# ScalarE makes 28 of the 128 gated one-hot rows of each round

**Trace summary.** One profiled execution on the slowest core, in us unless ns is written; L12 is line 12 of the kernel. 1 busy time (PEld: TensorE's weight loads), 2 busy tenths in 40 slices (PEclk: granted clock), 3 DMA queues, 4 the chain that ended last, 5 costly groups with the idle time before them and its releaser, 6 DMA issues. The chain is left out here.

```text
span 3838.0 us, 39960 instructions
## 1 busy us (share of the span) xinstructions
PE 3654.0 (95%) x13726; PEld 2084.1 (54%) x13726; DVE 2597.6 (68%) x6024; ACT 699.3 (18%) x1575; POOL 1635.7 (43%) x1498
## 2 busy tenths in 40 slices
PE   5888989999999999999989899899999999999997
PEld 3456776655555555554455567665555555555543
DVE  7784879977667667677624748899777555565444
ACT  1152366300000000000013425661000000000000
POOL 0210155466566544444402003554877564444330
PEclk9989999999999999999999999999999999999999
DMA  6323045799999999999830122558999999899774
GB/s 270 104 90 116 19 141 149 253 368 389 381 369 377 379 376 371 376 375 361 347 125 2 68 105 73 148 152 299 407 410 410 379 346 368 341 357 356 293 299 156
DMA packets 365049, 1026.96 MB, mean 268 GB/s; under 512 B 30352, under 2 KB 132016, under 8 KB 364208
## 3 DMA queue, kind: packets, MB, share of 16 engines
q0 software_dynamic: 147456, 536.94, 36.5%
q1 hardware_dynamic: 118352, 436.07, 29.7%
q10 hardware_dynamic: 99040, 51.40, 4.9%
HBM read 965.07 MB, written 59.22 MB: 267 GB/s over the span
## 5 line engine op out<-in xcount | busy, mean ns | idle before, releaser
L1860 PE MATMUL ps<-colsT,arena 128*128 128x384 f32 x4096 | 1370.1, 489 | 4.3 <-DMA arena<-in_peer_ut 4.3
L1860 PEld LDWEIGHTS ps<-colsT,arena 128*128 128x128 f32 x4096 | 780.6, 191 | 585.9 <-issue 104.1
L1896 PE MATMUL ps<-arena 128*128 128x512 f32 x1536 | 676.5, 592 | 0.0
L1388 POOL DMA_INDIRECT proj<-in_peer_u,eidx x336 | 476.5, 1418 | 240.3 <-DVE modbc L1573 106.0
L1388 POOL DMA_INDIRECT proj<-in_peer_v,eidx x335 | 359.9, 1074 | 316.4 <-DVE colsT L1584 217.2
L1896 PEld LDWEIGHTS ps<-arena 128*128 128x128 f32 x1536 | 291.8, 190 | 345.2 <-issue 317.6
L1374 POOL TENSOR_SCALAR x<-iota,modbc 128x128 f32<-128x128 f32 x192 | 145.3, 772 | 692.2 <-ACT modbc L1699 550.2
L1573 DVE CUSTOM_DVE_ANT_0 proj<-proj,rows 128x1024 f32<-128x1024 f32 x336 | 399.6, 1223 | 57.7 <-DMA proj<-in_peer_u,eidx 55.7
L1584 DVE SCALAR_TENSOR_TENSOR colsT<-proj,modbc,colsT 128x1024 f32<-128x1024 f32 x330 | 409.6, 1286 | 14.2 <-DMA proj<-in_peer_v,eidx 14.1
L1388 POOL DMA_INDIRECT modbc<-in_peer_v,eidx x177 | 200.4, 1132 | 325.8 <-DVE colsT L1584 259.7
L1896 PE MATMUL ps<-arena,rows 128*128 128x512 f32 x768 | 337.8, 592 | 0.0
(11 more groups left out here) (293 smaller groups left out, 3736.8 us busy)
## 6 DMA issues: line engine op xcount, KB each, us to landing
arena<-in_peer_ut SPq DMA_DIRECT2D x256, 512.0 KB, 6.8
arena<-in_peer_v SPq DMA_DIRECT2D x256, 512.0 KB, 6.7
gmat_d<-arena ACTq DMA_DIRECT2D x24, 2048.0 KB, 10.1
arena<-gmat_d SPq DMA_DIRECT2D x64, 768.0 KB, 9.0
proj<-in_w_adaT SPq DMA_DIRECT2D x51, 512.0 KB, 9.3
modbc<-in_w_adaT SPq DMA_DIRECT2D x19, 512.0 KB, 9.0
rows<-in_w_adaT SPq DMA_DIRECT2D x18, 512.0 KB, 3.5
arena<-in_w_in SPq DMA_DIRECT2D x2, 4224.0 KB, 16.3
```

The source lines that it names most:

```text
L1388: pool.indirect_dma_start(ring[slots[at]], None, tab, bass.IndirectOffsetOnAxis(ap=eidx[:, b * SLOTS + q:b * SLOTS + q + 1], axis=0)).then ...
L1860: mm = pe.matmul(ps[:, 2 + j % 2, 0:ND], utab[:, j % UR, k], hT[:, k, NG:T], start=(k == 0), stop=(k == KT - 1))
L1896: mm = pe.matmul(ps[:, Y_BANKS[2 * d + c2], :], wT[j % CR][:, d * P:(d + 1) * P], vtab[:, j % VR, c2 * 512:(c2 + 1) * 512], start=(j == 0) ...
```

**Starting point.**

| | value |
|---|---|
| median time | 3838.21 us |
| profiled execution | 3839.85 us, span 3838.0 us, mean granted clock 0.983 |
| TensorE busy, whole span | 3654.0 us (95%) |
| VectorE busy, whole span | 2597.6 us (68%) |
| ScalarE busy, whole span | 699.3 us (18%) |
| GpSimd busy, whole span | 1635.7 us (43%) |
| 600 to 700 us, in the rounds of the first layer: busy TensorE / VectorE / ScalarE / GpSimd | 91.61 / 91.15 / 64.46 / 59.33 us |
| 760 to 800 us, behind them: the same | 40.00 / 38.31 / 5.33 / 26.93 us |
| VectorE's gated rows (L1535) | 768 instructions, 212.9 us |
| VectorE's wait for the exponentials (L1467 for L1683), 450 to 760 us | 13.6 us in 3 waits |

**Task.**

```python
s = jnp.einsum('nhpd,hpkd->nhpk', q, subkeys)
sv, si = lax.top_k(s, PEER_TOPK)
...
experts = jnp.take_along_axis(cand_idx, top_pos, axis=-1)
gates = jax.nn.softmax(top_v, axis=-1)
...
act = jax.nn.gelu(jnp.einsum('td,tkd->tk', xb, u[eb]), approximate=False)
return jnp.einsum('tk,tkd->td', gb * act, v[eb])
```

**Patch.** In every step but the first of a round, the rows of the last four tokens (one quad) are made by ScalarE: |iota - j| into the ring row, and then relu(gate - gate x that), which is the gate where the index matches and 0 elsewhere. The negated gates of those 28 tokens are copied at the start of a round. ScalarE makes the rows for step s + 1 behind its evictions and row marks of step s and ahead of its gelu. TensorE waits for them by a semaphore of their own.

```diff
-                    for t in range(16 * step, 16 * step + 16):
+                    for t in range(16 * step, 16 * step + (16 if step == 0 else 12)):
...
-                        act.wait_ge(b_made, (d - 1) * P)
+                        act.wait_ge(b_made, (d - 1) * V_TOK)
...
+                    late = ps[:, 0, 2 * P:3 * P].rearrange("p (s t) -> p s t", t=16)[:, 1:, 12:16]
+                    act.activation(less_g[d % 2].rearrange("p (s t) -> p s t", t=4), late, ACT.Copy, scale=-1.0).then_inc(act_less, 1)
+
+                def gated_rows(d, step):
+                    if step == 0:
+                        act.wait_ge(act_less, d + 1)
+                    for i in range(4):
+                        t = 16 * step + 28 + i
+                        row = bring[:, t % B_TOK]
+                        if i == 0:
+                            act.wait_ge(g_mm, (d * P + t - B_TOK) // 4 + 1)
+                        c.done(act.activation(row, iota128[:, :], ACT.Abs, scale=-1.0, bias=ijgT[:, d % 2, 1, t:t + 1]))
+                    c.wait()
+                    for i in range(4):
+                        t = 16 * step + 28 + i
+                        row = bring[:, t % B_TOK]
+                        m = 4 * step + i
+                        act.activation(row, row, ACT.Relu, scale=less_g[d % 2][:, m:m + 1],
+                                       bias=ijgT[:, d % 2, 2, t:t + 1]).then_inc(act_rows, 1)
...
                         spread(k - 1, 4 * step)
                         spread(k - 1, 4 * step + 2)
+                        if step < G_STEPS - 1:
+                            gated_rows(k - 1, step)
                         filler_out(k, step)
...
-                        pe.wait_ge(b_made, 4 * n + 4)
+                        s, late = q // 4, q % 4 == 3 and q > 3
+                        if late:
+                            pe.wait_ge(act_rows, d * S_TOK + 4 * s)
+                        else:
+                            pe.wait_ge(b_made, d * V_TOK + 4 * (q + 1) - 4 * max(0, s - 1))
```

More of the change, by code:

```diff
@@ L174, in build @@
     tr_mm, tr_out, a_made, b_made = sem("tr_mm"), sem("tr_out"), sem("a_made"), sem("b_made")
-    p_made = sem("p_made")
+    p_made, act_rows, act_less = sem("p_made"), sem("act_rows"), sem("act_less")
     g_mm, g_out, g_sent = sem("g_mm"), sem("g_out"), [sem("g_sent0"), sem("g_sent1")]
@@ L1221, in build @@
         ijgT = region(modbc, 2 * D, 2, 3, P)
+        less_g = [region(small, 64 + 32 * q, 28) for q in range(2)]
         dots = region(modbc, 6 * D, len(GB), SLOTS)
@@ L1247, in build @@
         Y_BANKS = (0, 1, 4, 5, 6, 7)
+        V_TOK, S_TOK = P - 4 * (P // 16 - 1), 4 * (P // 16 - 1)
         ROUNDS = [("u", 0), ("u", 1), ("v", 0), ("v", 1)]
```

**Estimate beforehand.** TensorE was taken as the bound in the gate-matrix rounds. About 11 us (filled) and 8 us (unfilled steps) made 15 to 20 per layer, 30 to 40 in two, less some given back: 3868 us, 8 in 10 between 3843 and 3888.

**After the run.** Run time went up by 1.1%.

The kernel after the change took 3882.35 us (median of 4 runs, 3879.78 to 3885.6), against 3841.78 us of the kernel before in the same comparison. The ratio is 1.0107, with a 95% interval of 1.0094 to 1.0119: about 41 us slower. The profiled execution has a span of 3878.0 us, 40.0 us more than before.

A forecast was written before the change was run, and what follows sets the result against it.

The forecast's parts named there:

- VectorE's relief: Gate-matrix rounds: 168 of 768 rows leave VectorE, about 45 us in all, none of it a wait of TensorE.
- The strongest way to the other side: Rounds: VectorE paces them through ring and routing, so waits go, about 3822 us; faster by over 0.3% given 0.08.
- most of the cost lies in steps with a filler: Some 15 of 21 changed steps per layer: ScalarE overdrawn by 0.7 to 0.9 us each, about 11 us.
- each unfilled step costs 2.65 us: Three steps per layer without filler: TensorE already waits for ScalarE's evictions, so all 2.65 us count, about 8 us.
- the unfilled step of the first round: First round of a layer: one of three steps without filler, each taken to cost the whole 2.65 us.
- a freer GpSimd: Rounds: GpSimd's rows waited beside VectorE's long index operations, which move; some time comes back, no size given.
- the score copies may add some: The step with the scores in a round: may add some cost, no size given.

**Why the prediction was right in direction and range, and wrong in where the time goes.**

**The main cause.** The change costs 41 us because ScalarE, which takes its work in order, now makes rows for 2.9 us ahead of evictions that TensorE waits for, and because TensorE's matmuls behind such a wait often run at the lower clock (14.9 us more of busy time with the same matmuls). Most of it falls in four places per layer: the last two quads (groups of four tokens) of step 1 and of step 4, in the second and the third round. Ahead of step 1 TensorE has no filler, that is, no other matmuls to do meanwhile. Ahead of step 4 it has one, but there ScalarE also makes copies of scores, for 1.9 us. With those four given back to VectorE and the other 17 left on ScalarE, the kernel took 3848.27 us, 4 us over before (3844.21). With only those four on ScalarE it took 3873.3 us, 29 us over. With ScalarE's work added and its rows used by nobody it took 3882.88 us, 39 us over.

**That VectorE's relief would not count: right.** The argument was that TensorE waits for ScalarE, GpSimd and the indices, and never for VectorE. VectorE's busy time fell by 44.6 us. Without those rows and without ScalarE's new work the kernel took 3835.59 us, 0.18% less: of 46 us, 7 came through, and in the first layer that gain arose from matmuls at the higher clock behind a wait for GpSimd's rows, which the forecast had not named. VectorE was busy for nine tenths of the rounds and still not their pace, since it can't run further ahead than the ring of 16 tokens; with the relief alone its wait for TensorE grew from 12.0 to 30.3 us in the first layer, where some 23 us of work were gone. With ScalarE's new work in place the relief gave nothing: the first layer's rounds lose 19.6 us with it and 19.6 us without it. The strongest way to the other side, in which VectorE paces the rounds and the kernel takes 3822 us, did not happen, and these runs show why.

**That most of the cost lies in steps with a filler: wrong.** I had ScalarE overdrawn by 0.7 to 0.9 us in each of some 15 filled steps per layer, about 11 us. (The program has 13 with expert products and four with query products.) I compared ScalarE's idle time in such a step (1.29 and 0.4 us) with its new work of 2.65 us and took the difference for TensorE's loss. Two things were wrong with that. I took the time before the gelu from a step in which ScalarE had least of it, and left out a third idle stretch. In the kernel before, 0.30 us stand before the second eviction too, and 1.86 us before the next gelu:

```profile
699.95 0.60 ACT L1723 ACTIVATE arena<-ps 128x512 f32<-128x512 f32 x1 [0.40 <-PE ps L1887]
700.85 0.60 ACT L1723 ACTIVATE arena<-ps 128x512 f32<-128x512 f32 x1 [0.30 <-PE ps L1887]
...
707.92 0.49 ACT L1689 ACTIVATE rows<-ps 128x384 f32<-128x384 f32 x1 [1.86 <-PE ps L1860]
```

And what ScalarE is behind is not yet TensorE's loss. After the change two consecutive filled steps of the third round start 8.86 us apart on TensorE, as before (8.85), and the next at 9.22. ScalarE's own work for such a step went from 678.41 to 687.68 us, 9.27 us; so it falls behind by 0.4 us a step, and the third quad's wait stays at 0.25 us because the eviction has some slack first. In the second round TensorE was behind by 7.17 us at the end of step 1 and by 7.52 us at the start of step 4: 0.35 us for two filled steps where this term had 1.4 to 1.8. In the first round four steps have query products as fillers, which take 7.07 us instead of 5.33; those cost nothing at all. All filled steps of the first layer but step 4 of the second and third round cost about 4.6 us: 1.9, 1.3 and 1.4 us in the three rounds.

**That each unfilled step costs 2.65 us: right mechanism, size too small.** For step 1 of the second and third round, which has no filler ahead of it, it was 4.5 and 4.3 us. In the second round 2.84 us of that are longer waits and 1.63 us are slower matmuls, after a wait of 3.61 us and at a granted clock of 0.55. TensorE's clock is the term that I had left out. The longer waits are 0.2 us above what I had, which the relus account for: four take 1.65 us where I had 1.28. One took 482 ns, against 386 ns for an absolute value of the same shape. The relus read their scale from memory beside the bias, the absolute values only the bias. The Trainium skill says that each operand of that kind adds about 93 ns ("ScalarE: Activation LUTs", What ACT_TABLE_LOAD costs); the 96 ns here agree, though the two also differ in function and no run separates that.

**That the unfilled step of the first round costs as much: wrong.** TensorE waited there for GpSimd's rows before, 2.99 us, at the same moment. Now it waits for ScalarE for 3.61 us and GpSimd's rows are ready meanwhile, so the two waits overlap and the place costs 0.4 us (1.93 us behind after it, 1.54 before it). The same holds for the last step of the second round, where 3.27 us for GpSimd became 2.44 us for ScalarE and the kernel won back 2 us. The forecast had expected something back from a freer GpSimd, but GpSimd isn't faster: its four rows beside VectorE's long index operations took 6.56 us there, and 6.80 before.

**That the score copies may add some: the term that was not sized.** Step 4 cost 4.1 and 4.0 us in the second and third round, as much as the unfilled step. It does have a filler of 5.33 us, but ScalarE has rows (2.9 us), score copies (1.91 us) and the gelu to do ahead of the eviction. In step 4 of the first round, with such copies too, TensorE's fillers are query products and scores, some 9 us, and the wait there is 0.92 us as before.

**The sum.** The forecast of 15 to 20 us per layer was met by 19.7 us in the first layer, and the forecast time of 3868 us, 30 us over before, by 41 us over. Per layer it was 11 from filled steps and 8 from three unfilled ones. In the first layer it is 8.8 from two unfilled steps, 8.1 from two steps with score copies, about 4.6 from the other filled steps, and 1.8 us won back elsewhere. That the sum came out so near was luck: a term that was too large stood in for one that was nearly left out, and the slower matmuls, left out of it, for the third unfilled step, which cost almost nothing.

**What to carry to other kernels.**

In this kernel an engine that is lightly loaded (ScalarE, 18% of the span) and takes its work in order had a budget per place and not on average. So, for each thing that TensorE waits for, add up what stands ahead of it in that engine's order since its last input came, and compare with TensorE's filler in exactly that step. Work can go to such an engine in the steps where a filler hides it and stay away from those with no filler or with other extra work: with 17 of 21 places moved the kernel lost 4 us, with 21 it lost 41. And before moving work away from a busy engine, look for a wait that names it on the engine that sets the end; where there is none, the relief may be worth little (here 7 us of 46).

**What the runs showed of the hardware that was not expected.**

- Short waits can cost more than their length, as TensorE's clock can be lower behind them. After 3.61 us idle, 16 matmuls took 3.40 to 3.76 us instead of 2.02. After 2.50 us (third round of the first layer, step 4 of the kernel after) they took 3.53 us. In the last step of its second round they took 2.02 us after 2.44 us idle in the first layer, at a granted clock of 1.00, and 3.47 us after 2.45 us in the second layer, at 0.53. With only the four places on ScalarE, one wait of 2.86 us was followed by 2.02 us (clock 1.00) and another by 3.42 (0.56). So the length of the wait alone doesn't tell which it is.
- The same gap can bear another name. The wait of 0.81 us in step 6 of the third round is put down to VectorE's rows in the kernel after, and to ScalarE's eviction in the run with ScalarE's work alone; the wait of 2.5 us in step 4 is the other way round. Several releasers come within a fraction of a microsecond there, so the length can be trusted more than the name. With ScalarE's work alone:

```profile
702.86 3.53 PE L1910 MATMUL ps<-x,modbc 128*128 128x128 f32 x16 [2.51 <-DVE x L1537]
723.00 2.02 PE L1910 MATMUL ps<-x,modbc 128*128 128x128 f32 x16 [0.81 <-ACT arena L1744]
```

The same two waits in the kernel after:

```profile
700.25 3.53 PE L1914 MATMUL ps<-x,modbc 128*128 128x128 f32 x16 [2.50 <-ACT arena L1744]
...
720.39 2.02 PE L1914 MATMUL ps<-x,modbc 128*128 128x128 f32 x16 [0.81 <-DVE x L1537]
```
